# A decoder layer on eight cores: the FFN's normed rows transposed by DMA, and a new order of the first loads

## The edit

In the FFN, SyncE starts eight DMA transposes of 128 x 128 bf16 for each block of 128 rows, from xb2 in SBUF straight into x1nT. TensorE's eight transposes into PSUM and VectorE's copy out of it stay for the last 34 rows alone. ScalarE's squaring of the next block, which writes xb2, waits until the eight transposes of the block before have landed. W_dn's two halves get a semaphore each, and the first window's first two down blocks run over the first half of the contraction before they wait for the second. At the start of the kernel, w_in is loaded ahead of most rows of x, constants move from ScalarE's queue to SyncE's behind w_in, block 0's projections come ahead of the transposes of blocks 2 to 4, and VectorE's and GpSimd's work is reordered accordingly.

```diff
 # FFN, TensorE
-    def norm_tr(n):
-        M = norm_rows(n)
-        pe.wait_ge(s.n_xb, n - 3)
-        before = claim(TR2[n % 2], s.n_xT, n - 3)
-        pe.wait_ge(before[0], before[1])
+    def norm_tr_mini():
+        M = MCOLS
+        pe.wait_ge(s.n_xb, MINI - 3)
+        before = claim(TR2[0], s.n_xT, 1)
+        if before is not None:
+            pe.wait_ge(before[0], before[1])
...
-    def down(w, i):
+    def down(w, i, j0=0, j1=NJ):
...
             else:
-                pe.wait_ge(s.n_xT, 4 * w)
+                pe.wait_ge(s.d_xT, 512 * w)
             for j in range(NJ):
                 up(w, j)
         if w == 0:
-            pe.wait_ge(s.d_wdn, 32)
-        for i in range(4):
-            if w < LAST:
-                norm_tr(4 * w + 4 + i)
+
+            pe.wait_ge(s.d_wdn[0], 16)
+            down(0, 0, 0, NJ // 2)
+            down(0, 1, 0, NJ // 2)
+            pe.wait_ge(s.d_wdn[1], 16)
+            down(0, 0, NJ // 2, NJ)
+            down(0, 1, NJ // 2, NJ)
+        for i in range(2 if w == 0 else 0, 4):
             down(w, i)
...
 # FFN, ScalarE: the squaring that writes xb2
         if n >= 5:
-            act.wait_ge(s.n_tr, n - 4)
+            act.wait_ge(s.d_xT, 128 * (n - 4))
...
 # FFN, VectorE
-    def norm_evac(n):
-        M = norm_rows(n)
-        dve.wait_ge(s.n_tr, n - 3)
-        i = n % 4
-        out = t.x1nT_m[:] if n == MINI else t.x1nT[:, :, i * 128:(i + 1) * 128]
-        dve.tensor_copy(out=out, in_=bank_bf(t, TR2[n % 2])[:, :, 0:M]).then_inc(s.n_xT, 1)
+    def norm_evac_mini():
+        dve.wait_ge(s.n_tr, 1)
+        dve.tensor_copy(out=t.x1nT_m[:], in_=bank_bf(t, TR2[0])[:, :, 0:MCOLS]).then_inc(s.n_xT, 1)
...
 # FFN, SyncE
+    def transpose(n):
+
+        i = n % 4
+        sp.wait_ge(s.n_xb, n - 3)
+        sp.wait_ge(s.up_mm, 2 * NJ * (n // 4))
+        for c in range(8):
+            sp.dma_start(out=t.x1nT[:, c, i * 128:(i + 1) * 128], in_=t.xb2[:, c * 128:(c + 1) * 128], transpose=True).then_inc(s.d_xT, 16)
...
             if w < LAST:
                 load_norm(4 * w + 4 + i)
+                if 4 * w + i > 0:
+                    transpose(4 * w + 3 + i)
             if w == LAST - 1 and i == 3:
                 load_norm(MINI)
+                transpose(MINI - 1)
...
 # mix, TensorE
-    for a in range(5):
-        a_tr(a)
+    a_tr(0)
+    a_tr(1)
...
     ins.then_inc(s.z_mm, 1)
+    for a in range(2, 5):
+        a_tr(a)
...
 # mix, SyncE
+    load_win(0)
+    load_win(1)
     sp.dma_start(out=t.ident_f[:], in_=d.c_ident).then_inc(s.d_ident, 16)
...
+    load_win(2)
+    load_win(3)
     load_x(1)
-    for c in range(4):
+    for c in range(4, 8):
         load_win(c)
-    load_x(2)
-    load_win(4)
-    load_win(5)
-    load_x(3)
-    load_win(6)
-    load_win(7)
-    load_x(4)
+    sp.dma_start(out=t.b_kvu[:], in_=d.b_in[:, 512:1280].partition_broadcast(128)).then_inc(s.d_kvu, 16)
+    for a in range(2, 5):
+        load_x(a)
```

More of the change, by code:

```diff
@@ L218, in build_program @@
         s.s_exp = sem("s_exp")
-        s.d_const = sem("d_const")
         s.u0_zero = sem("u0_zero")
@@ L232, in build_program @@
         s.g_rstd = sem("g_rstd")
+        s.d_gpm = sem("d_gpm")
         s.dd0_zero = sem("dd0_zero")
@@ L239, in build_program @@
         s.mhalf = sem("mhalf")
+        s.d_kvu = sem("d_kvu")
+        s.d_const = sem("d_const")
         s.d_fillb = sem("d_fillb")
@@ L251, in build_program @@
         s.m_conv = sem("m_conv")
-        s.d_wdn = sem("d_wdn")
+        s.d_xT = sem("d_xT")
+        s.d_wdn = [sem("d_wdn0"), sem("d_wdn1")]
         s.d_x1in = [sem("d_x1in0"), sem("d_x1in1")]
@@ L857, in mix_act @@
     act.dma_start(out=t.cw_in[0:44, 3, :], in_=d.conv_b.rearrange("o (c p) -> (o c) p", p=128)).then_inc(s.d_cw, 16)
[L858 to L864, removed]
     for a in range(5):
         a_sq(a)
-    act.wait_ge(s.fm, 3)
+    act.wait_ge(s.fm, 2)
     act.wait_ge(s.z_mm, 1)
@@ L1050, in z_out @@
         dve.wait_ge(s.g_rstd, p + 1)
+        if p == 0:
+            dve.wait_ge(s.d_gpm, 16)
         for half in range(2):
@@ L1141, in mix_dve @@
     dve.tensor_scalar(out=t.fmq[:], in0=t.fm[:, 0:4], scalar1=0.125, scalar2=None, op0=ALU.mult).then_inc(s.fm, 1)
[L1142 to L1150, removed]
+    a_mean(0)
+    scale_win(0)
+    a_scale(0)
+    scale_win(1)
+    a_evac(0)
+    scale_win(2)
+    scale_win(3)
+    a_mean(1)
+    scale_win(4)
+    a_scale(1)
+    scale_win(5)
+    a_evac(1)
+    scale_win(6)
+    scale_win(7)
+    a_mean(2)
     dve.wait_ge(s.row_tr, 2)
     dve.tensor_copy(out=t.cwb[:].rearrange("p c i -> p i c"), in_=bank(t, PTB)[:, 0:176].rearrange("p (i c) -> p i c", i=4)).then_inc(s.cw_sb, 1)
[L1153 to L1156, removed]
     step(dve.tensor_reduce(out=t.meta_rows[:], in_=t.ident_f[:, 112:128], axis=AX.X, op=ALU.add))
-    a_evac(4)
+    a_scale(2)
+    a_evac(2)
+    a_mean(3)
+    a_scale(3)
+    a_evac(3)
+    a_mean(4)
+    dve.wait_ge(s.d_kvu, 16)
     dve.wait_ge(s.z_mm, 4)
     dve.tensor_tensor(out=t.z0[:, 0:256], in0=bank(t, PTB)[:, 0:256], in1=t.b_kvu[:, 0:256], op=ALU.add).then_inc(s.z0, 1)
+    a_scale(4)
+    dve.wait_ge(s.z_mm, 5)
+    dve.tensor_tensor(out=t.z0[:, 256:768], in0=bank(t, 7), in1=t.b_kvu[:, 256:768], op=ALU.add).then_inc(s.z0, 1)
+    a_evac(4)
     dve.wait_ge(s.z0, 1)
     dve.tensor_scalar(out=t.v0[:], in0=t.z0[:, 128:256], scalar1=t.meta_rows[:], scalar2=None, op0=ALU.mult)
-    dve.wait_ge(s.z_mm, 5)
-    dve.tensor_tensor(out=t.z0[:, 256:768], in0=bank(t, 7), in1=t.b_kvu[:, 256:768], op=ALU.add).then_inc(s.z0, 1)
+    step(dve.tensor_copy(out=t.b_k[:], in_=t.b_kvu[:, 0:128]))
+    dve.wait_ge(s.d_const, 80)
+    dve.tensor_scalar(out=t.nsink[:], in0=t.sink_bc[:], scalar1=-1.0, scalar2=None, op0=ALU.mult).then_inc(s.fm, 1)
+    dve.tensor_tensor(out=t.W_pool[:].rearrange("p g e -> p (g e)"), in0=t.wp_in[:], in1=t.ps_bc[:], op=ALU.mult).then_inc(s.wpool, 1)
+    dve.wait_ge(s.wpool, 1)
     dve.wait_ge(s.fm, 3)
@@ L1334, in mix_pool @@
     pool.memset(t.q0z[:], 0.0).then_inc(s.q0_zero, 1)
-    pool.dma_start(out=t.B[:], in_=d.c_bias.rearrange("p (h k) -> p h k", h=8)).then_inc(s.d_bias, 16)
     pool.memset(t.dd0[:], 0.0).then_inc(s.dd0_zero, 1)
@@ L1339, in mix_pool @@
     pool.wait_ge(s.mhalf, 1)
-    for a in range(5):
+    for a in range(2):
+        a_pow(a)
+    pool.dma_start(out=t.B[:], in_=d.c_bias.rearrange("p (h k) -> p h k", h=8)).then_inc(s.d_bias, 16)
+    for a in range(2, 5):
         a_pow(a)
@@ L1352, in mix_pool @@
     den_sum(0)
+    sums(1, 1)
     a_pow(8)
     a_pow(9)
+    sums(1, 2)
     pool.dma_start(out=t.Kc[:], in_=d.ck.rearrange("b k c -> k b c")).then_inc(s.d_kc, 16)
-    sums(1, 1)
-    sums(1, 2)
     for p in range(NSLOT):
@@ L1438, in mix_sp @@
     sp.dma_start(out=t.x[0][112:128, :], in_=d.meta).then_inc(s.d_x[0], 16)
+    load_win(2)
+    load_win(3)
     load_x(1)
-    for c in range(4):
+    for c in range(4, 8):
         load_win(c)
-    load_x(2)
-    load_win(4)
-    load_win(5)
-    load_x(3)
-    load_win(6)
-    load_win(7)
-    load_x(4)
+    sp.dma_start(out=t.b_kvu[:], in_=d.b_in[:, 512:1280].partition_broadcast(128)).then_inc(s.d_kvu, 16)
+    for a in range(2, 5):
+        load_x(a)
+    sp.dma_start(out=t.sink_bc[:], in_=d.sinks.partition_broadcast(128)).then_inc(s.d_const, 16)
+    sp.dma_start(out=t.wp_in[:].rearrange("p (g e) -> p g e", g=4), in_=d.w_pool.rearrange("(g c) e -> c g e", c=128)).then_inc(s.d_const, 16)
+    sp.dma_start(out=t.ps_bc[:], in_=d.pool_scale.partition_broadcast(128)).then_inc(s.d_const, 16)
+    sp.dma_start(out=t.b_v[:], in_=d.b_in[:, 640:768].partition_broadcast(128)).then_inc(s.d_const, 16)
+    sp.dma_start(out=t.cinv[:], in_=d.c_cinv.rearrange("o (g t) -> o g t", g=4).partition_broadcast(128)).then_inc(s.d_const, 16)
     load_x(5)
@@ L1458, in mix_sp @@
         load_wo(c)
+    sp.dma_start(out=t.g_post_mix_bc[:], in_=d.g_post_mix.partition_broadcast(128)).then_inc(s.d_gpm, 16)
     for a in range(9, 13):
@@ L1540, in ffn_pe @@
     claim = st.banks.claim
-    def norm_tr(n):
-        M = norm_rows(n)
-        pe.wait_ge(s.n_xb, n - 3)
-        before = claim(TR2[n % 2], s.n_xT, n - 3)
-        pe.wait_ge(before[0], before[1])
+    def norm_tr_mini():
[4 more added lines that the diff above has]
+            pe.wait_ge(before[0], before[1])
         for c in range(8):
-            ins = pe.transpose(out=bank_bf(t, TR2[n % 2])[:, c, 0:M], in_=t.xb2[0:M, c * 128:(c + 1) * 128],
+            ins = pe.transpose(out=bank_bf(t, TR2[0])[:, c, 0:M], in_=t.xb2[0:M, c * 128:(c + 1) * 128],
                                identity=t.ident_b[0:M, 0:M])
@@ L1570, in down @@
             bk = tail_banks(n)[half]
-            before = claim(bk, s.t_y, 2 * n + half + 1)
-            pe.wait_ge(before[0], before[1])
-            for j in range(NJ):
+            if j0 == 0:
+                before = claim(bk, s.t_y, 2 * n + half + 1)
+                pe.wait_ge(before[0], before[1])
+            for j in range(j0, j1):
```

(18 more changed lines are left out.)

## The computation

```python
z    = rms_norm(x, g_pre_mix) @ w_in + b_in           # q, k, v, u
mix  = concat(rms_norm(attention(q, k, v)), rms_norm(pooling(u))) @ w_o
x    = x + rms_norm(mix, g_post_mix)
up   = rms_norm(x, g_pre_ffn) @ w_up                  # 1024 -> 2 * 2816
c    = causal depthwise conv of width 3 over positions (up)
x    = x + rms_norm((gelu(c[:, :2816]) * c[:, 2816:]) @ w_down, g_post_ffn)
```

## Baseline

| | us |
|---|---|
| median of 3 runs | 1555.16 |
| the profiled execution's own time | 1554.9 |
| its span, slowest core | 1553.8 |
| TensorE matmuls busy | 1410.3 (91%) |
| VectorE busy | 977.1 (63%) |
| ScalarE busy | 805.7 (52%) |
| GpSimd busy | 525.6 (34%) |
| up matmuls, share of the chain that ended last | 39% |
| down matmuls, share of the chain that ended last | 20% |
| transposes into x1nT, share of the chain that ended last | 1% |

### Its profile

The page is one execution under the profiler, slowest core; times in us unless marked ns, Lnnn a source line. Parts: engine busy times, 40 slices in busy tenths (PEclk is TensorE's granted clock), DMA queues, the critical chain, the costliest instruction groups (busy, mean ns, idle before and its releaser), DMA issues.

```text
span 1553.8 us, 27901 instructions; the slowest of 8 cores (1541.1 to 1553.8 us)
## 1 busy us (share of the span) xinstructions
PE 1410.3 (91%) x8546; PEld 709.8 (46%) x8546; DVE 977.1 (63%) x1934; ACT 805.7 (52%) x1795; POOL 525.6 (34%) x619
## 2 busy tenths in 40 slices
PE   1677989899889669979999999999999999999998
PEld 0434555444445334435445445445445445444453
DVE  3456576677777646735855865865865855755871
ACT  1456676687777545623543643643643644634531
POOL 1144243354554424312332432322332332332321
PEclk9989899899999979989999999999999999999999
DMA  8499352657854459952022022022022022023004
GB/s 238 162 225 204 75 118 39 154 98 152 169 108 69 69 80 145 178 110 41 14 55 42 14 55 41 14 55 41 14 55 41 14 55 41 14 47 44 15 4 66
DMA packets 46498, 123.40 MB, mean 79 GB/s; under 512 B 13601, under 2 KB 23039, under 8 KB 46032
## 3 DMA queue, kind: packets, MB, share of 16 engines
q0 software_dynamic: 21584, 53.84, 22.7%
q1 hardware_dynamic: 23156, 66.13, 15.9%
q10 hardware_dynamic: 1612, 1.63, 0.5%
HBM read 104.99 MB, written 54.24 MB: 102 GB/s over the span
## 4 chain that ended last, share of the span: by engine, by line
PE 74%; DVE 10%; issue 5%; DMA 4%; ACT 3%; POOL 2%; SPq 1%; another core or an unknown queue 1%; DVEq 0%; ACTq 0%; POOLq 0%
PE ps L1562 39%; PE ps L1578 20%; PE ps L613 5%; DVE mx L989 3%; PE ps L514 3%; PE ps L563 2%; DMA y_prompt<-z 2%; DVE z L1052 2%; DMA W_up<-w_in 1%; ACT z L836 1%; ACT xb L767 1%; PE ps L1548 1%; DMA x<-xp 1%; DVE xT L966 1%; POOL win L1299 1%
## 5 line engine op out<-in xcount | busy, mean ns | idle before, releaser
L1733 DVE SCALAR_TENSOR_TENSOR cc<-ps,cwb,cc 128x510 f32<-128x510 f32 x704 | 482.4, 742 | 162.8 <-ACT cc L1645 160.6
L1562 PE MATMUL ps<-xT,W_up 128*128 128x512 bf16 x2176 | 472.4, 379 | 1.1 <-DVE x1nT_m L1722 0.7
L1645 ACT ACTIVATE cc<-ps,cwb 128x510 f32<-128x510 f32 x352 | 273.3, 777 | 301.9 <-PE ps L1562 296.0
L1857 POOL TENSOR_TENSOR a_sb<-cc,cc 128x510 bf16<-128x510 f32 x176 | 225.6, 1282 | 433.0 <-ACT cc L1652 431.3
L1562 PEld LDWEIGHTS ps<-xT,W_up 128*128 128x128 bf16 x2176 | 212.7, 98 | 257.9 <-issue 2.1
L1578 PE MATMUL ps<-W_dn,a_sb 128*128 128x512 bf16 (+1 forms) x1408 | 311.0, 381 | 0.0
L1578 PEld LDWEIGHTS ps<-W_dn,a_sb 128*128 128x128 bf16 (+1 forms) x1408 | 150.3, 108 | 148.3 <-issue 4.3
L1246 POOL TENSOR_TENSOR stat<-stat,mhalf 128x1 f32<-128x1 f32 (+1 forms) x103 | 69.0, 670 | 305.0 <-DVE stat L412 304.3
L797 ACT ACTIVATE P<-ps,nm 128x256 bf16<-128x256 f32 (+2 forms) x264 | 120.2, 460 | 79.9 <-DVE nm L993 52.2
L514 PE MATMUL ps<-xT,W_in 128*128 128x512 bf16 x576 | 140.8, 390 | 0.0
L613 PE MATMUL ps<-W_o,mixT 128*128 128x512 bf16 x528 | 137.0, 407 | 3.8 <-DVE mixT L1041 1.1
(11 more groups left out here) (205 smaller groups left out, 1489.6 us busy)
## 6 DMA issues: line engine op xcount, KB each, us to landing
y_prompt<-z POOLq DMA_DIRECT2D x56, 512.0 KB, 5.4
x<-xp SPq DMA_DIRECT2D x32, 512.0 KB, 6.3
x_in<-y_prompt SPq DMA_DIRECT2D x28, 512.0 KB, 4.1
W_up<-w_up POOLq DMA_DIRECT2D x16, 384.0 KB, 6.0
W_dn<-w_down POOLq DMA_DIRECT2D x2, 2816.0 KB, 68.8
W_up<-w_in SPq DMA_DIRECT2D x8, 640.0 KB, 14.1
W_up<-w_o SPq DMA_DIRECT2D x8, 512.0 KB, 5.6
y_prompt<-z POOLq DMA_DIRECT2D x8, 504.0 KB, 5.5
```

What stands on the lines that cost most here:

```text
L1562: ins = pe.matmul(out=bank(t, bk), lhsT=up_weights(t, hv, j, c), rhs=t.x1nT[:, c, :], start=(c == 0), stop=(c == 7))
L1645: act.activation(out=t.cc[k % 2][hv][:, 0:WOUT], in_=bank(t, GV[k % 2][hv])[:, 2:512], func=AF.Identity, bias=t.cwb[:, ch, 3:4], scale=t.c ...
L1733: dve.scalar_tensor_tensor(out=c, in0=bank(t, GV[k % 2][hv])[:, i:i + WOUT], scalar=t.cwb[:, hv * NJ + j, i:i + 1], in1=c, op0=ALU.mult, o ...
L1857: pool.tensor_tensor(out=t.a_sb[:, j, 0:WOUT], in0=c[0][:, 0:WOUT], in1=c[1][:, 0:WOUT], op=ALU.mult).then_inc(s.a_mul, 1)
```

## Timing with the edit

The edit cost 8.2% of the run time.

The changed kernel took 1683.05 us (median of 4 runs, 1682.12 to 1686.16). Against runs of the kernel before on the same chip it takes 1.0822 times as long, 95% interval 1.0801 to 1.0843.

A forecast was written before the change was run, and what follows sets the result against it. The tensor engine was taken to bound the FFN, with 38 us of down matmuls per window to hide the new transpose chain. 1555.2 - 27.6 gained + 73.5 exposed = 1601 us, between 1518 and 1710.

The forecast's parts named there:

- a new serial chain of norm, transposes and landing: At FFN window ends: next block's norm waits for the block before to be moved; 10.5 us exposed at each of seven.
- The form of the sum: Next window can start four times a block's transposes plus 10.5 us after the up half, against 38 us of down half.
- the time T of a block's eight transposes: FFN, per block: assumed 9.5 us, since each transpose rearranges 16,384 two-byte elements; hidden only if under 6.9 us.
- the exposed time: Part of the new chain the down half does not hide: 10.5 us at each of seven window ends, 73.5 us.
- The gains: Time gone from the old chain: transpose groups, wait for W_dn and part of the wait for x, 27.6 us.
- TensorE's transposes: FFN down halves: 28 groups of eight, 0.45 us each, leave the chain, about 12.6 us saved.
- the wait for the down weights W_dn: The 8.00 us wait goes, since the first half of W_dn is now waited for alone.
- an earlier start of the FFN: Kernel start: part of the 13.26 us wait for x goes, of which 7 are counted.
- The way out that was named: FFN: transposes cost no more than plain moves, eight take 6.6 us and hide; 1528 us; about 4 in 10 with neighbourhood.
- 1309 ns for one DMA transpose: Skill's figure as alternative for the FFN's transposes: a block's eight take 10.5 us and the time is 1629 us.

## Review

### Why the prediction was right in its direction and wrong in its size

The main cause of the 8.2%: in these runs SyncE starts a transposing DMA only about every 1.24 us, with 64 rows as with 128, so a block's eight transposes take 11.7 to 12.4 us until the last has landed, and they stand in series with the 3.6 us norm of the next block through one buffer. Four blocks and three norms need 58.7 us, and the down half that should hide them lasts 38.5 us: TensorE waits about 20 us at each of seven window ends, 141 us in all. With the transposes put back on TensorE alone the kernel took 1537.7 us; with half as many transposes of full size it took 1583.4 us, and with as many of half the size still 1676 us.

- Forecast: slower, by a new serial chain of norm, transposes and landing that outlasts the down half. That was right. The form of the sum, four times a block's transposes plus 10.5 us against 38 us, holds: 4 x 11.95 + 3 x 3.6 = 58.6 us, and 58.7 was measured.
- The step that failed is the size of one term, the time T of a block's eight transposes, assumed at 9.5 us without a row for it. It measured 11.95 us on average: seven steps of 1.24 us, one of them longer in most blocks, and 2.33 us from the start of the eighth to its landing. Because the sum takes T four times and everything beyond 38 us is exposed, 2.45 us too little in T is 9.8 us at each of seven window ends, 69 of the 82 us by which the forecast of 1601 us fell short; the exposed time was put at 73.5 us and is 141.3.
- A term was missing: TensorE's granted clock behind a gap. It was 0.61 of full speed in a gap and 0.67 in the first 7 us after it, and the up matmuls took 17.0 us more in all. Shorter gaps did not save this: with half as many transposes and gaps of 3.8 to 5.9 us, and one of 10.2, they still took 16.3 us more.
- The gains were put at 27.6 us and came to 34.0: 13.2 from TensorE's transposes (forecast 12.6), 10.5 around the wait for the down weights W_dn (8.0), 10.3 from an earlier start of the FFN (7). The kernel with TensorE's transposes, which keeps the last two and not the first, shows a gain of 1.3% against the kernel before.
- The way out that was named, that transposes cost no more than plain moves and eight take 6.6 us and hide, is wrong twice. A transpose keeps SyncE 1.20 us and a plain move of the same tile 0.60 us; and plain moves in the transposes' place, which took 6.3 us for a window's first block and 9.0 to 10.5 for the others in the second window's turn, left gaps of 6.4 to 11.9 us and a time of 1600.8 us. The 0.33 us to issue was that of another shape, a load of 512 KB.
- The Trainium skill, "VectorE: DVE Perf Modes", section "The three transpose paths", has 1309 ns for one DMA transpose of 128 x 128 bf16; the trace has one every 1.24 us, close to it. That page has no landing time to add; here it was 2.33 us, and seven steps of 1309 ns with it would make an estimate of 11.5 us against the 11.95 measured.
- The Trainium skill, "Advanced Engine Details and Errata", section "X-Bar Transpose (TRN2)", says that "TRN2 transpose DMAs are as fast as regular DMAs". For tiles of 32 KB, counted in the time of the engine that starts them, that doesn't hold in these runs: 1.20 us against 0.60 us of SyncE's time for each.

### What to carry to other kernels

Before work moves to a DMA queue, count its instructions times the queue's time for one of that very kind and shape, and add the landing. Then set that sum against the stretch that should hide it. Here 32 transposes of 1.24 us stood against 38.5 us of matmuls, which could not fit even with everything else out of the way. A transposition that costs TensorE 0.45 us for eight tiles is hard to beat with eight DMAs that keep one queue busy for over 10 us. And where one buffer links producer and DMA, producer time and DMA time add up: with a second buffer the gap fell from 20 to about 8 us. A gap also has a price behind it: here 2.3 to 2.4 us of slower matmuls for each on average, whether the gaps lasted about 20 us or 4 to 6.

### What the runs showed of the hardware that was not expected

The price of a DMA transpose does not go with its size between 64 and 128 rows: 1.198 us and 1.202 us of SyncE's time, median of 224. A plain move of a 128 x 128 bf16 tile costs 0.60 us, nearly twice the 0.33 us of a 512 KB load in the kernel before, and that same load cost 0.50 us in the changed kernel, whose queue also carries the transposes.

How long the last DMA of a block took to land went with what ran beside it. With eight transposes it was 2.33 us in nearly all blocks; GpSimd's store of y_prompt then starts 6.4 us ahead of the last transpose (812.75 against 819.10 us). With four transposes a block, and with eight plain moves in their place, it was 2.37 and 1.86 us behind the first block of a window, without a store beside it, and 3.4 to 6.0 us where the store starts close to the last DMA (795.07 against 794.72 us, and 795.25 against 795.75). SyncE's load of x_in follows each of these blocks. So the store is the likely cause; no run took it away.

From gaps of about 20 us to gaps of about 5 us, the loss behind them hardly shrank: the up matmuls took 17.0 us more in all behind gaps of about 20 us, and 16.3 us more behind gaps of 3.8 to 5.9 us and one of 10.2.
